# Block two's attention: values as the stationary operand, probabilities scaled before they are turned, outputs gathered by feature

**Trace summary.** One profiled execution on the slowest core, in us unless ns is written; L12 is line 12 of the kernel. 1 busy time (PEld: TensorE's weight loads), 2 busy tenths in 40 slices (PEclk: granted clock), 3 DMA queues, 4 the chain that ended last, 5 costly groups with the idle time before them and its releaser, 6 DMA issues.

```text
span 2965.5 us, 41378 instructions
## 1 busy us (share of the span) xinstructions
PE 2920.9 (98%) x15088; PEld 2457.2 (83%) x15096; DVE 1514.6 (51%) x3195; ACT 838.4 (28%) x1963; POOL 1934.9 (65%) x2192
## 2 busy tenths in 40 slices
PE   9999999999999999999999999999999999999999
PEld 8888888888888878888888888888888888888887
DVE  3444355577712766777124736663234655674332
ACT  1221223322201533222012226552112214563110
POOL 6556554899977788999765951226778674213776
PEclk9999999999999999999999999999999999999999
DMA  4222221233222222232323320112233331111222
GB/s 147 83 88 83 92 82 58 78 100 100 93 100 86 86 86 75 97 100 94 111 100 107 107 86 30 37 37 74 97 114 117 97 103 61 34 40 44 93 93 92
DMA packets 71497, 251.99 MB, mean 85 GB/s; under 512 B 8576, under 2 KB 9600, under 8 KB 70528
## 3 DMA queue, kind: packets, MB, share of 16 engines
q1 hardware_dynamic: 66976, 234.91, 24.2%
q10 hardware_dynamic: 4320, 14.42, 1.4%
HBM read 239.87 MB, written 2.10 MB: 82 GB/s over the span
## 4 chain that ended last, share of the span: by engine, by line
PE 91%; DVE 4%; POOL 2%; issue 2%; ACT 1%; DMA 0%; DVEq 0%; ACTq 0%; SPq 0%; POOLq 0%
PE bank L421 24%; PE bank L423 24%; PE bank L422 24%; PE bank L2143 3%; PE bank L2128 2%; POOL w_lo L2496 1%; PE bank L461 1%; PE bank L448 1%; PE bank L453 1%; PE bank L1536 1%; PE bank L449 1%; PE bank L2109 1%; DVE at_st L2236 1%; POOL w_hi L2492 0%; PE bank L754 0%
## 5 line engine op out<-in xcount | busy, mean ns | idle before, releaser
L2496 POOL TENSOR_TENSOR w_lo<-w_raw,w_hi 128x256 fp32r<-128x256 f32 x1728 | 1402.6, 842 | 36.0
L2492 POOL TENSOR_SCALAR w_hi<-w_raw 128x1024 fp32r<-128x1024 f32 x432 | 489.7, 1133 | 963.8 <-PE bank L423 870.1
L421 PE MATMUL bank<-in_hi,w_hi 128*128 128x512 f32 x1408 | 554.5, 394 | 0.7 <-POOL w_lo L2496 0.7
L423 PE MATMUL bank<-in_hi,w_lo 128*128 128x512 f32 x1408 | 548.7, 390 | 0.0
L422 PE MATMUL bank<-in_lo,w_hi 128*128 128x512 f32 x1408 | 548.2, 389 | 0.0
L421 PE MATMUL bank<-z_hi,w_hi 128*128 128x512 f32 x976 | 393.4, 403 | 0.0
L423 PE MATMUL bank<-z_hi,w_lo 128*128 128x512 f32 x976 | 382.2, 392 | 0.0
L422 PE MATMUL bank<-z_lo,w_hi 128*128 128x512 f32 x976 | 381.8, 391 | 0.0
L423 PEld LDWEIGHTS bank<-in_hi,w_lo 128*128 128x128 f32 x1408 | 264.3, 188 | 55.4
L421 PEld LDWEIGHTS bank<-in_hi,w_hi 128*128 128x128 f32 x1408 | 264.5, 188 | 53.7 <-issue 1.1
L422 PEld LDWEIGHTS bank<-in_lo,w_hi 128*128 128x128 f32 x1408 | 264.6, 188 | 53.2
(11 more groups left out here) (459 smaller groups left out, 5142.0 us busy)
## 6 DMA issues: line engine op xcount, KB each, us to landing
w_raw<-in_units SPq DMA_DIRECT2D x434, 512.0 KB, 3.4
o_all<-in_cmp_w ACTq DMA_DIRECT2D x4, 1024.0 KB, 6.2
x_res<-in_x ACTq DMA_DIRECT2D x4, 512.0 KB, 7.7
bias<-in_bias ACTq DMA_DIRECT2D x8, 256.0 KB, 2.5
mem_in<-in_mem ACTq DMA_DIRECT2D x2, 1024.0 KB, 7.6
nsa_q_hi<-nsa_q_hi SPq DMA_DIRECT2D x16, 128.0 KB, 2.3
nsa_q_lo<-nsa_q_lo SPq DMA_DIRECT2D x16, 128.0 KB, 2.3
out<-x_res ACTq DMA_DIRECT2D x4, 512.0 KB, 2.6
```

The source lines that it names most:

```text
L421: pe.matmul(out, hi[:, w], rh, start=start and n == 0, stop=False)
L423: last = pe.matmul(out, lo[:, w], rh, start=False, stop=stop and n == len(tiles) - 1)
L2492: d = c.s.unit_hi.on(pool.tensor_scalar(c.w_hi[s][:, :], c.w_raw[s][:, :], 1.0, 0.0, ALU.mult, ALU.add))
L2496: last = pool.tensor_tensor(c.w_lo[s][:, w], c.w_raw[s][:, w], c.w_hi[s][:, w].bitcast(F32), ALU.subtract)
```

**Starting point.**

| what | value |
|---|---|
| time, median of 3 runs | 2966.61 us (2963.41 to 2971.27) |
| the profiled execution | 2967.01 us, span 2965.5 us |
| TensorE busy | 2920.9 us, 98% |
| VectorE busy | 1514.6 us, 51% |
| ScalarE busy | 838.4 us, 28% |
| GpSimd busy | 1934.9 us, 65% |
| chain that ended last, by engine | PE 91%, DVE 4%, POOL 2%, issue 2%, ACT 1% |
| L2143 (values) in that chain | 3% |
| L2128 (turning the probabilities) in that chain | 2% |

**Computes.**

```python
def _masked_softmax(s, mask):
    ...
    e = jnp.exp(s - m)
    d = jnp.sum(e, axis=-1, keepdims=True)
    return e / jnp.where(d > 0.0, d, 1.0)

# NSA: 8 heads of 64, 2 groups of keys and values; three masked attentions (compressed, selected, window)
o = g[..., 0, :] * to_bthd(o_c) + g[..., 1, :] * to_bthd(o_s) + g[..., 2, :] * to_bthd(o_w)
# FOX: 8 heads of 64, causal, with a forget bias on the logits
p = _masked_softmax(s, kpos[None, :] <= t[:, None])
return jnp.einsum('bhqk,bkhd->bqhd', p.astype(v.dtype), v)
# memory: 4 heads of 128 over 256 memory rows
p = jax.nn.softmax(s, axis=-1)
return jnp.einsum('bhtm,bmhd->bthd', p.astype(v.dtype), v).reshape(B, T, MEM_WIDTH)
# then, in each layer
o_a = o_a * jax.nn.silu(nsa_silu)     # and likewise o_b (FOX) and o_m (memory)
```

**Change tried.** Three things move together. The probabilities are scaled in place by gate over row sum on VectorE, before they are turned (the turn now comes three steps behind the logits, the values five). In the multiplication with the values the values are the stationary operand, 64 columns for one head, and the two heads of a pair write the two halves of PSUM's partitions, their passes alternating; compressed, selected and window attention of a tile add up in the same PSUM columns. The outputs so come out by feature: ScalarE copies them once per half chunk, and the turning of output rows goes away, as do VectorE's stores. Rings grow from three to four buffers (probabilities) and five (turned), and the two heads of a kind now follow each other in the task list.

```diff
+P_RING, PT_RING = 4, 5
...
-        return out + [Task(layer, n, i, j, "fox") for j in range(2)] + [Task(layer, n, i, 0, "mem")]
+        out = [Task(layer, n, pair, i, 0, "cmp")] + [Task(layer, n, pair, i, j, kind) for kind in ("sel", "win", "fox") for j in range(2)]
+        return out + [Task(layer, n, pair, i, 0, "mem")]
...
+TURN_AFTER, VALUES_AFTER = 3, 5
+COLUMNS_OUT = {15: [("nsa", 0)], 5: [("fox", 1), ("mem", 1)]}
...
-        if 0 <= now - 4 < TASKS:
-            pe_output(pe, c, tasks[now - 4])
-        if 0 <= now - 2 < TASKS:
-            pe_turn(pe, c, tasks[now - 2])
+        if 0 <= now - VALUES_AFTER < TASKS:
+            pe_output(pe, c, tasks, tasks[now - VALUES_AFTER])
+        if 0 <= now - TURN_AFTER < TASKS:
+            pe_turn(pe, c, tasks[now - TURN_AFTER])
...
-        if n and step in BACK:
-            pe_back(pe, c, layer, n - 1, BACK[step], 6 if now == TASKS + 7 else 7)
...
 def pe_turn(pe, c, t):
     u = 3 + t.index % 2
     b, p = c.bank[u], probabilities(c, t)
-    pe.wait_ge(*c.s.exponentials[t.t])
+    pe.wait_ge(*c.s.scaled[t.t])
...
-    for s, v in enumerate(values):
-        m = pe.matmul(o, pt[:, s * P:s * P + P], v, start=s == 0, stop=s == len(values) - 1)
+    if t.kind in SIDE_BY_SIDE:
+        both = [tasks[t.index - 2], t]
+        sides = [values_of(c, x) for x in both]
+        for s in range(t.tiles):
+            for x, side in zip(both, sides):
+                rows = slice(x.j * HD, (x.j + 1) * HD)
+                m = pe.matmul(c.bank[u][rows, cols], side[s], c.at_pt[x.index % PT_RING][:, s * P:s * P + P], start=first and s == 0,
+                              stop=s == t.tiles - 1, skip_group_check=True)
+    else:
+        for s, v in enumerate(values_of(c, t)):
+            m = pe.matmul(c.bank[u][:, cols], v, c.at_pt[t.index % PT_RING][:, s * P:s * P + P], start=first and s == 0,
+                          stop=s == t.tiles - 1, skip_group_check=True)
...
+def act_columns_out(act, c, layer, kind, n, pair):
...
+    bank = c.bank[6 if of else 5][:, :].rearrange("p (t q) -> p t q", q=P)
+    src = bank[:, 2 * of - 2:2 * of, :] if of else bank[:, a:b + 1:b - a, :]
+    c.s.columns_out.on(act.activation(c.o_cols[of][:, a:b + 1:b - a, :], src, ACT.Copy), (kind, layer, n, pair))
...
-        if 0 <= now - 5 < TASKS:
-            dve_store(dve, c, tasks[now - 5])
...
         if 0 <= now - 2 < TASKS:
-            if a.kind == "cmp":
...
+            dve_scale(dve, c, tasks[now - 2])
...
+def dve_scale(dve, c, t):
+
+    st, p = c.at_st[t.index % 6], probabilities(c, t)
+    dve.wait_ge(*c.s.dve_step["total", t.t])
...
+    elif t.which is not None:
+        col = 3 * t.n + 12 * t.j + t.which
+        m = dve.tensor_scalar(p[:, 0:t.keys], p[:, 0:t.keys], st[:, 8:9], c.gate[:, t.i, col:col + 1], ALU.mult, ALU.mult)
+    else:
+        m = dve.tensor_scalar(p[:, 0:t.keys], p[:, 0:t.keys], st[:, 8:9], None, ALU.mult)
+    c.s.scaled.on(m, t.t)
```

More of the change, by code:

```diff
@@ L116, in __init__ @@
         self.prepared, self.gate_rows, self.short_turned_out = new("layer_prepared"), new("gate_rows_ready"), new("short_turned_copied_out")
-        self.gated = new("output_gated")
+        self.gated, self.scaled, self.columns_out = new("output_gated"), new("probabilities_scaled"), new("output_columns_out")
         self.widened = new("factor_widened")
@@ L322, in block_two @@
         a = Area(self.nc, work)
-        self.at_p = [a.take(f"at_p{j}", [P, T]) for j in range(3)]
-        self.at_pt = [a.take(f"at_pt{j}", [P, T]) for j in range(3)]
-        self.o_rows = [[a.take(f"o_rows{s}{j}", [P, TT, P]) for j in range(3)] for s in range(2)]
+        self.at_p = [a.take(f"at_p{j}", [P, T]) for j in range(P_RING)]
+        self.at_pt = [a.take(f"at_pt{j}", [P, T]) for j in range(PT_RING)]
+        self.o_cols = [a.take(f"o_cols{j}", [P, TT, P]) for j in range(3)]
         assert a.at <= FREE, a.at
@@ L2004, with __init__ @@
 class Task:
-    def __init__(self, layer, n, i, j, kind):
-        self.layer, self.n, self.i, self.j, self.kind = layer, n, i, j, kind
+    def __init__(self, layer, n, pair, i, j, kind):
+        self.layer, self.n, self.pair, self.i, self.j, self.kind = layer, n, pair, i, j, kind
         self.q = slice(i * P, i * P + P)
@@ L2013, in __init__, with tile @@
         self.index = self.t = None
+TILE_PAIRS = ((0, 3), (1, 2))
+SIDE_BY_SIDE = ("sel", "win", "fox")
 def tasks_of(layer):
-    def tile(n, i):
-        out = [Task(layer, n, i, 0, "cmp")] + [Task(layer, n, i, j, kind) for j in range(2) for kind in ("sel", "win")]
-        return out + [Task(layer, n, i, j, "fox") for j in range(2)] + [Task(layer, n, i, 0, "mem")]
+    def tile(n, pair, i):
+        out = [Task(layer, n, pair, i, 0, "cmp")] + [Task(layer, n, pair, i, j, kind) for kind in ("sel", "win", "fox") for j in range(2)]
+        return out + [Task(layer, n, pair, i, 0, "mem")]
     out = []
     for n in range(4):
-        for a, b in ((0, 3), (1, 2)):
-            for pair in zip(tile(n, a), tile(n, b)):
-                out += pair
+        for pair, (a, b) in enumerate(TILE_PAIRS):
+            for both in zip(tile(n, pair, a), tile(n, pair, b)):
+                out += both
     for index, t in enumerate(out):
@@ L2053, in probabilities, with with_values, out_columns @@
 def probabilities(c, t):
-    return c.cmp_p[t.index % 2] if t.kind == "cmp" else c.at_p[t.index % 3]
+    return c.cmp_p[t.index % 2] if t.kind == "cmp" else c.at_p[t.index % P_RING]
+def with_values(c, tasks, t):
+    return tasks[t.index + 2] if t.kind in SIDE_BY_SIDE and t.j == 0 else t
+def out_columns(t):
+    slot = int(t.i > 1) if t.pair == 0 else t.i - 1
+    return slice(t.i * P, t.i * P + P) if t.kind in ("cmp", "sel", "win") else slice((slot + 2 * (t.kind == "mem")) * P, (slot + 2 * (t.kind == "mem") + 1) * P)
 def pe_attend(pe, c, layer):
@@ L2081, in pe_attend @@
             pe_merge_unit(pe, c, layer, z, 0, 5)
[L2084 to L2091, removed]
 def pe_logits(pe, c, t):
@@ L2130, in pe_turn, with pe_output @@
     c.free[u] = c.s.turned_out[t.t]
-def pe_output(pe, c, t):
-    u = 5 + t.index % 2
-    o, pt, values = c.bank[u][:, 0:t.width], c.at_pt[t.index % 3], values_of(c, t)
+def pe_output(pe, c, tasks, t):
+    if with_values(c, tasks, t) is not t:
+        return
+    u = 6 if t.kind in ("fox", "mem") else 5
+    cols = out_columns(t)
     if t.index == 0:
@@ L2140, in pe_output @@
     pe.wait_ge(*c.s.turned_out[t.t])
-    pe_free(pe, c, u)
-    for s, v in enumerate(values):
-        m = pe.matmul(o, pt[:, s * P:s * P + P], v, start=s == 0, stop=s == len(values) - 1)
+    first = t.kind in ("cmp", "fox") and t.i == TILE_PAIRS[t.pair][0]
+    if first:
+        pe_free(pe, c, u)
+    if t.kind in SIDE_BY_SIDE:
[10 more added lines that the diff above has]
+                          stop=s == t.tiles - 1, skip_group_check=True)
     c.s.weighted.on(m, t.t)
-    c.free[u] = c.s.stored[t.t]
+    if t.i == TILE_PAIRS[t.pair][1] and t.kind in ("win", "mem"):
+        c.free[u] = c.s.columns_out["nsa" if t.kind == "win" else "mem", t.layer, t.n, t.pair]
 def act_attend(act, c, layer):
@@ L2150, in act_attend @@
     for now in range(STEPS):
-        if 0 <= now - 2 < TASKS:
-            t = tasks[now - 2]
+        if 0 <= now - TURN_AFTER < TASKS:
+            t = tasks[now - TURN_AFTER]
             act.wait_ge(*c.s.turned[t.t])
-            if t.index >= 3:
-                act.wait_ge(*c.s.weighted[t.t - 3])
-            c.s.turned_out.on(act.activation(c.at_pt[t.index % 3][:, 0:t.keys], c.bank[3 + t.index % 2][:, 0:t.keys], ACT.Copy), t.t)
+            if t.index >= PT_RING:
+                act.wait_ge(*c.s.weighted[with_values(c, tasks, tasks[t.index - PT_RING]).t])
+            c.s.turned_out.on(act.activation(c.at_pt[t.index % PT_RING][:, 0:t.keys], c.bank[3 + t.index % 2][:, 0:t.keys], ACT.Copy), t.t)
         if now < TASKS:
@@ L2160, in act_attend @@
             act.wait_ge(*c.s.maximum[t.t])
-            if t.index >= 3:
-                act.wait_ge(*c.s.turned[t.t - 3])
+            if t.index >= P_RING:
+                act.wait_ge(*c.s.turned[t.t - P_RING])
             if t.index < 2:
@@ L2169, in act_attend @@
             c.s.exponentials.on(m, t.t)
+        p, step = divmod(now, CHUNK // 2)
+        if step in COLUMNS_OUT:
+            for kind, pairs_ago in COLUMNS_OUT[step]:
+                if 0 <= p - pairs_ago < 8:
+                    act_columns_out(act, c, layer, kind, *divmod(p - pairs_ago, 2))
         n, step = divmod(now, CHUNK)
@@ L2181, in act_attend @@
             c.s.hi_done.on(act.activation(c.o_hi[j][:, n - 1, :], c.o_all[:, n - 1 + 4 * j, :], ACT.Copy), ("back", layer, n - 1, j))
+def act_columns_out(act, c, layer, kind, n, pair):
+    a, b = TILE_PAIRS[pair]
+    of = {"nsa": 0, "fox": 1, "mem": 2}[kind]
+    last = layer * TASKS + CHUNK * n + CHUNK // 2 * pair + {"nsa": 9, "fox": 15, "mem": 15}[kind]
+    act.wait_ge(*c.s.weighted[last])
+    if n:
```

(46 more changed lines are left out.)

**Estimate beforehand.** TensorE was taken to bound the kernel. Of a 68 us ceiling, narrow pairs' 7 us a layer, plus half the removed row turns and room beside projections, made about 9 a layer, 18 in all: 2949 us, range 2918 to 2971.

**Effect.** Change in run time: +0.57%.

The changed kernel takes 2986.15 us (median of 4 runs, 2985.06 to 2987.80) against 2968.94 us before (4 runs): a ratio of 1.0057, 95% interval 1.0042 to 1.0072. It is 17 us slower, outside the forecast range of 2918 to 2971 us. The profiled execution took 2986.01 us.

The account below looks back on a forecast made before the run.

Parts of the forecast that it names:

- TensorE sets the pace: Where the change acts, TensorE was said to be busy in 98% of the span, with the other engines following it.
- a pass with 64 columns to load: Multiplication with the values: loading 64 columns takes 134 ns, 0.06 us less than the 128-column load of 0.19 us.
- a ring of logits, row maximum, scaling and turn: Attention, 512-key tile: turn waits for scaling, later logits for the turn; 2.9 us per two steps, about TensorE's present need.
- the wide pairs of query tiles (0 and 3): Attention of tiles 0 and 3: forecast to gain nothing, the 2.9 us for two steps being about TensorE's present need.
- The narrow pairs (tiles 1 and 2): Attention of the narrower pairs: estimated gain of 0.3 us in each of 24 double steps, 7 us in a layer.
- some room beside the gate projections: Attention beside gate projections: with half the removed row turns, lifts the gain from 7 to about 9 us a layer.
- A 512-column scaling: VectorE's in-place scaling of probabilities: put at no less than 0.42 us, from the 64x512 row.
- The prediction's own way to the other side: Scaling takes 0.97 us; 24 wide double steps grow 0.5 us each, 24 us in both layers; 2973 us; slower 0.16.
- VectorE's stores and scalings: VectorE's work in the attention: it loses the stores and gains the scalings, called nearly even.
- the ceiling of 68 us: Most the change could save: about 28 us from passes, 6 from row turns, some 34 a layer, 68 in all.

**Why the prediction was wrong.**

**The main cause.** The change puts VectorE's scaling between the exponentials and TensorE's turn, and lets the turn follow three steps behind the logits. In VectorE's queue the scaling stands behind the row maximum of the task two steps later, which waits for logits that TensorE has yet to make, and TensorE's next logits stand behind the turn: a ring that closes within two steps. TensorE waited 60.1 us for scalings. With the turn one step later and the values one step later, and no other difference, the kernel took 2947.2 us instead of 2986.2, and those waits were 9.6 us. So the distance of the turn cost 39 us. It turned a gain of 24 us (2947.2 against 2971.0 before on that chip) into a loss of 17 us. The clock has little part in this: over the span 0.995 was granted as changed and 0.996 with the later turn.

**What held.** The prediction said that TensorE sets the pace, that a pass with 64 columns to load is shorter by 0.06 us, and that a ring of logits, row maximum, scaling and turn would eat most of the gain. The load took 137 ns instead of 194. For four key tiles two heads took 2 x 0.89 = 1.78 us before; after, 1.02 us from the first pass to the turn. The reason for the shorter pass is in part another, as the passes of the two heads run side by side (last section). The estimate for the wide pairs of query tiles (0 and 3), that they gain nothing, came true after the first half chunk (a half chunk is the 16 tasks of one pair of tiles): 27.8 to 28.7 us each against 28.1 or 28.2. That is in part luck. In the third half chunk of the second layer the four double steps (two steps, one for each tile) of selected and window attention grew from 12.2 to 13.0 us together, and the one with the projection and that of the memory task shrank from 7.7 to 7.0 and from 2.95 to 2.45 us.

**The step that failed.** The narrow pairs (tiles 1 and 2) were to gain 0.3 us in each double step, 7 us in a layer, "and some room beside the gate projections" was counted as a gain. In the second layer their four half chunks lost 8.9 us, and the projections made it worse. The ring was reckoned in the steady step, where TensorE is never away. A projection takes TensorE for 5.5 us, and meanwhile VectorE stands with a row maximum at the head of its queue and a scaling, whose exponentials are ready, behind it. When TensorE comes back it makes the next logits and then waits for everything VectorE has not done: the double step with the first projection of such a half chunk went from 8.85 to 10.14 us. The other seven double steps, which were to gain too, lost another 1.3 us together. The first half chunk, on which the prediction said nothing, lost another 4.1 us in the second layer; TensorE waited 5.2 us for scalings in it, but the granted clock there also fell from 1.00 to 0.90, so not all of the 4.1 us need be the ring's.

**Terms that were too small.** A 512-column scaling was put at 0.42 us, from a row of 64 partitions beside which GpSimd did not run. It measured 0.54 us with a gate; without one it took 0.48 us in eight cases and 0.93 us in the eight beside a GpSimd split (medians). The prediction's own way to the other side, scalings of 0.97 us and a time of 2973 us, so had the right size for those, and pointed at the ring, but looked for the loss in the length of the operation. VectorE's stores and scalings were called nearly even, yet VectorE was busy for 163.7 us in the second layer's attention instead of 153.0. Without any scaling, the turn waiting for the exponentials alone, the kernel took 2938.2 us, 48 us less than as changed; with the later turn the same scalings cost only 2947.2 - 2938.2 = 9 us. The rest was the place in the ring.

**A term left out.** Between the last half-width pass and the next load for a turn the changed kernel shows a gap that no wait explains (timeline; PEld is the loading):

```profile
1908.61 0.85 PEld L2161 LDWEIGHTS bank<-at_pt,sel_v 128*64 128x64 f32 x16
...
1909.63 0.42 PEld L2136 LDWEIGHTS bank<-ident,at_p 128*128 128x128 f32 x4 [0.17 <-issue]
```

The sixteen loads end at 1909.46 and the next starts at 1909.63, 0.17 us later. Counted from start to start of the passes, the turn follows the last half-width pass by 0.20 us, and followed the last full-width one by 0.11 us before; on the way into a half-width group the step is longer by 0.09 us as well (medians of the traces). That is 0.18 us for each pair of tasks, over 96 pairs in both layers an estimated 17 us off the ceiling of 68 us. The Trainium skill, "TensorEngine Tiling (Array Packing)", Key Properties, says that changing the tiling mode drains TensorE; the gap agrees. The faster kernel with the later turn has the same gaps, so they are not the cause of the loss. The ceiling itself was too high: without any scaling the kernel was 33 us faster than before (2938.2 against 2971.0), and what took the rest of the 68 us beyond these gaps was not separated.

**What was tried and was not the cause.** Moving the scaling ahead of the row maximum, with the turn as close as in the change, left the time at 2983.8 us: TensorE's waits fell to 38.0 us, but ScalarE's waits for the row maximum rose from 24.4 to 64.5 us, and an estimated 8 us went to a lower granted clock (wide half chunks of 30.4 us at 0.89, 28.6 us at 1.00). With the later turn as well it took 2965.5 us, still 18 more than the later turn alone. So the order on VectorE is not at fault by itself; with the later turn the change's order is the better one. In the old orientation, scaling before the turn took 2996.4 us, and 2994.6 us with the later turn. There the later turn does not help; TensorE's values wait for VectorE's stores instead (17.5 us). So the new orientation is worth 47 us when the turn has room, though this includes that VectorE's stores are gone, and the change as made showed 10 us of it (2996.4 against 2986.2). What bounds the old orientation there stays open.

**What to carry to other kernels.**

When an operation of another engine is put between two steps of a software pipeline, look for the ring that it closes: which queue it stands in, what stands ahead of it there, and whom that waits for; then give its consumer a step more, which here cost two constants and no memory. Reckon the ring not only in the steady step but also where one engine is away for long (here a projection of over 5 us), because in-order queues keep ready work behind work that can't start. Moving the operation within its queue may only hand the wait to another pair of engines, so compare the waits of all engines and not only those of the slowest.

**What the runs showed of the hardware.**

Small VectorE operations became slow while GpSimd split weights. After a projection of the changed kernel (2580.7 to 2586.4 us, in its second layer), the gate factor of a compressed task on 128x2 elements took 0.57 us and its scaling on 128x62 elements 0.71 us, beside GpSimd's run from 2587.70; their medians over the kernel are 0.161 and 0.224 us. Of the 32 such pairs eight were slow, all of them beside a GpSimd split, and none of the other 24 was. GpSimd's splits mostly wait for the last product of a unit to free a buffer (888.6 of the 981.1 us that GpSimd stood idle before them), so the next one falls behind a projection, on the very scalings that TensorE then waits for. The Trainium skill, "GPSIMD Engine Reference", section 1, says that GpSimd shares its SBUF interfaces with VectorE and contends with VectorE instructions that have two SBUF inputs; both of these have two, and the durations agree.

Half-width passes of 32-bit floats for two heads run side by side. In the trace of the changed kernel the passes of the two heads, one for each column half, start 7 ns apart, and so do their loads (medians); the next two follow after 0.109 us. A full-width pass with a 128-column load took 0.112 us from start to start before. So two passes now take the time of one. What a lone half-width pass would take no run shows.
